# A hybrid encoder block on eight cores: the maps of the delta rule in dead storage, two more stream slots, and ga ahead of wa

### What does this kernel compute?

```python
n = rms_norm(h, g_mix)
b_a, c_a, x_a, qkv, z, beta_f, beta_b, alpha_f, alpha_b, gate_a, gate_dn = split(n @ w_in)
y_a = c_a * dwconv_centred(b_a * x_a, conv_a)
q, k, v = split(silu(dwconv_centred(qkv, conv_qkv)))     # 4 heads of 128, q and k normalised
o = gated_delta_rule(q, k, v, g_f, bt_f) + flip(gated_delta_rule(flip(q), flip(k), flip(v), ...))
y_dn = rms_norm(o, g_dn_norm) * silu(z)
h = h + (sigmoid(gate_a) * (y_a @ w_a_out) + sigmoid(gate_dn) * (y_dn @ w_dn_out)) @ w_o
h = h + square(relu(rms_norm(h, g_ffn) @ w_ff1)) @ w_ff2
h = h + sigmoid(rms_norm(h, g_ple) @ w_ple_gate) * (p @ w_ple_proj)
out = rms_norm(h, g_final)
```

### What does the change do?

Three things are changed together.

First, the maps and the small tiles of the scan move out of `ring_c` and `a_wide` into tiles that nobody reads any more: the four `w_map` into `k_t`, `w_back` into `yx`, the own diagonal into `junk`, the own rows into `h_tok`, `u_back` into `q_conv`, the own queries into `k_t` and `q_sq`, and the step maps into `yx`, `k_t` and `h_tok`. So both slots of `ring_c` and the one of `a_wide` open when the second half of the inverse is done (`trix_s`), a new slot in `z_wide` opens after the last maps, and a new one in `yx` after step 4 of the scan: 17 slots.

Second, since `w_map` now overwrites the keys in `k_t`, `own_qk` runs ahead of the maps; the maps of the own chunk wait for VectorE to have read its bank (`qkd_s`), and `own_q` takes the wait for the maps that `own_qk` had.

Third, the job ga runs ahead of wa, and VectorE multiplies the two when wa is there.

```diff
-for _w, _n in (("wa", 2), ("ga", 2), ("gd", 2), ...
+for _w, _n in (("ga", 2), ("wa", 2), ("gd", 2), ...
...
-    for step in (("maps", 0), ("maps", OWN_MAPS), ("maps", 1), ("own_qk",), ("rows",), ("maps", 2), ("own_q",),
+    for step in (("own_qk",), ("maps", 0), ("maps", OWN_MAPS), ("maps", 1), ("rows",), ("maps", 2), ("own_q",),
                  ("maps", 3), ("links", 1), ("links", 2), ("links", 3), ("base", 0)):
...
-SLOTS_A, SLOTS_B, SLOTS_C = 5, 7, 3
+SLOTS_A, SLOTS_B, SLOTS_C = 5, 7, 5
...
-FREE_FROM += [(SCHEDULE.index(("links", NB - 1)), SLOTS_A + SLOTS_B + i, "links") for i in range(SLOTS_C - 1)]
-FREE_FROM += [(SCHEDULE.index(("step", 4)), SLOTS - 1, "scan")]
+FREE_FROM += [(SCHEDULE.index(("cross2", GROUPS - 1)), SLOTS_A + SLOTS_B + i, "inverse") for i in range(3)]
+FREE_FROM += [(SCHEDULE.index(("maps", NB - 1)), SLOTS - 2, "maps"), (SCHEDULE.index(("step", 4)), SLOTS - 1, "scan")]
...
-        a_wide_slot = a_lin
-        own_diag_lin, own_rows_lin = (c_lin[:, i * HP:(i + 1) * HP] for i in (2, 3))
-        w_map = [by_head(c_lin, i) for i in (0, 1, 5, 6)]
-        u_back, w_back = by_head(z_lin[:, A_N:], 0), by_head(c_lin, 4)
-        step_map = [None, *(by_head(a_lin, i) for i in range(4)), *(by_head(yx_lin, NB - 2 + i) for i in range(2))]
-        own_q_lin, own_q = z_lin[:, 0:HP], [by_head(z_lin, d, C) for d in range(DIRS)]
-        own_q_last_lin, own_q_last = z_lin[:, NB * HC:SH * C], by_head(z_lin[:, NB * HC:], 0, C)
+        late_slots = (ring_c[:, 0], ring_c[:, 1], a_lin, z_lin, yx_lin)
...
+        own_diag_lin, own_rows_lin = kept_lin, h_tok[:]
+        w_map = [by_head(k_lin, i) for i in range(NB)]
+        u_back, w_back = by_head(q_conv[:].rearrange("p e h n -> p (e h n)"), 0), by_head(yx_lin, 0)
+        step_map = [None, *(by_head(yx_lin, i) for i in range(4)), by_head(k_lin, 2), by_head(h_tok, 0)]
+        own_q_lin, own_q = k_lin[:, 0:HP], [by_head(k_lin, d, C) for d in range(DIRS)]
+        own_q_last_lin, own_q_last = q_sq[:].rearrange("p h n -> p (h n)"), q_sq[:]
...
-                elif by == "links":
-                    sp.wait_ge(link_s, NB - 1)
-                    sp.wait_ge(oq_s, 1)
+                elif by == "inverse":
+                    sp.wait_ge(trix_s, GROUPS)
+                elif by == "maps":
+                    sp.wait_ge(maps_s, NB + 1)
...
                 elif b == OWN_MAPS:
                     pe.wait_ge(ownx_s, 1)
                     pe.wait_ge(trix_s, GROUPS)
+                    pe.wait_ge(qkd_s, 1)
...
             def own_qk_():
                 pe.wait_ge(qs_s, 1)
                 pe.wait_ge(qsq_s, 1)
-                pe.wait_ge(wmap_s, 2)
+                pe.wait_ge(trix_s, 1)
...
             def own_q_():
                 pe.wait_ge(oqk_s, DIRS)
+                pe.wait_ge(wmap_s, 2)
...
-                if what == "ga":
-                    wait_direct(dve, "ga")
+                if what == "wa":
+                    wait_direct(dve, "wa")
                     V.tensor_tensor(mixed_tok, mixed_tok, sig_tok, ALU.mult).then_inc(gated_s, 1)
```

More of the change, by code:

```diff
@@ L72 @@
 JOBS = [(("q", 0), ("c", 0)), ("halo", ("q", 0)), (("b", 0), ("x", 0)), ("halo", ("b", 0), ("x", 0)), (("z", 0),)]
-for _w, _n in (("wa", 2), ("ga", 2), ("gd", 2), ("pp", 2), ("wd", 2), ("wo", 2), ("f1", D_FF // PW), ("f2", 2), ("pg", 2)):
+for _w, _n in (("ga", 2), ("wa", 2), ("gd", 2), ("pp", 2), ("wd", 2), ("wo", 2), ("f1", D_FF // PW), ("f2", 2), ("pg", 2)):
     JOBS += [((_w, _i), (_w, _i + 1)) for _i in range(0, _n, 2)]
@@ L366, in encoder_block @@
         halo_sb = sb("halo_sb", [P, H, 4])
-        ring_c = sb("ring_c", [P, SLOTS_C - 1, SLAB])
+        ring_c = sb("ring_c", [P, 2, SLAB])
         yx = sb("yx", [P, 2, GROUPS, GB, H, C])
@@ L483, in encoder_block @@
             "ident32_made", "seed_made", "level_made", "decayed_keys_made"))
-        gx_s, coef_s, kdec_s = (by_group(n) for n in ("gates_spread", "factors_spread", "decay_factors"))
+        gx_s = by_group("gates_spread")
         scol_s, trix_s, ownx_s = sem("scan_columns_made"), sem("scan_inverse"), sem("own_inverse")
@@ L521, in slab @@
                 return ring_b[:, r - SLOTS_A]
-            return ring_c[:, r - SLOTS_A - SLOTS_B] if r < SLOTS - 1 else a_wide_slot
+            return late_slots[r - SLOTS_A - SLOTS_B]
         def wait_slab(eng, s):
```

### What did one profiled run look like?

The page is one execution under the profiler, slowest core; times in us unless marked ns, Lnnn a source line. Parts: engine busy times, 40 slices in busy tenths (PEclk is TensorE's granted clock), DMA queues, the critical chain, the costliest instruction groups (busy, mean ns, idle before and its releaser), DMA issues.

```text
span 317.9 us, 5789 instructions; the slowest of 8 cores (307.1 to 317.9 us)
## 1 busy us (share of the span) xinstructions
PE 275.2 (87%) x2482; PEld 170.3 (54%) x2482; DVE 122.9 (39%) x273; ACT 101.7 (32%) x226; POOL 8.7 (3%) x19
## 2 busy tenths in 40 slices
PE   0589999999987999998799999979799999767753
PEld 0588897999963555646536556634333333212212
DVE  0875758598865225142102564222210000000232
ACT  2852759916243142815011301410111110000151
POOL 0000003000010000002200000000000000000000
PEclk9997999999977999999759999999999999999995
DMA  7999340041309999849306699999999999999800
GB/s 185 272 328 334 120 134 1 2 132 55 81 7 296 320 321 343 316 174 324 161 0 264 266 273 281 328 332 347 316 332 337 329 349 337 335 347 343 299 7 33
DMA packets 11402, 74.41 MB, mean 234 GB/s; under 512 B 1264, under 2 KB 1904, under 8 KB 2928
## 3 DMA queue, kind: packets, MB, share of 16 engines
q1 hardware_dynamic: 11376, 74.03, 70.3%
HBM read 73.77 MB, written 0.26 MB: 233 GB/s over the span
## 4 chain that ended last, share of the span: by engine, by line
PE 59%; DMA 14%; DVE 13%; ACT 7%; issue 4%; SPq 1%; DVEq 0%; ACTq 0%
PE dense L1005 28%; DMA ring_b<-stream 10%; PE extra L800 5%; DMA xn<-x_in 4%; PE extra L858 3%; PE dense L732 3%; PE dense L733 2%; PE dense L734 2%; PE extra L904 2%; PE extra L832 2%; PE dense L1021 2%; PE dense L1046 2%; DVE a_wide L1609 1%; ACT junk L1146 1%; PE extra L745 1%
## 5 line engine op out<-in xcount | busy, mean ns | idle before, releaser
L732 PE MATMUL dense<-n_hi,kv_hi 128*128 128x264 f32 x128 | 40.8, 318 | 12.4 <-DVE kv_lo L1383 11.6
L733 PE MATMUL dense<-n_lo,kv_hi 128*128 128x264 f32 x128 | 38.2, 298 | 0.0
L734 PE MATMUL dense<-n_hi,kv_lo 128*128 128x264 f32 x128 | 38.2, 298 | 0.0
L1005 PE MATMUL dense<-ring_b,k_t 128*64 128x512 f32 x96 | 32.7, 597 | 2.5 <-DMA ring_b<-stream 1.4
L732 PEld LDWEIGHTS dense<-n_hi,kv_hi 128*128 128x128 f32 x128 | 26.0, 203 | 13.3 <-DVE kv_lo L1383 11.6
L733 PEld LDWEIGHTS dense<-n_lo,kv_hi 128*128 128x128 f32 x128 | 26.1, 204 | 0.2 <-issue 0.2
L734 PEld LDWEIGHTS dense<-n_hi,kv_lo 128*128 128x128 f32 x128 | 25.9, 203 | 0.0
L1005 PE MATMUL dense<-ring_a,n_own 128*64 128x512 f32 x80 | 25.6, 635 | 0.3 <-ACT conv_t L1279 0.3
L1005 PE MATMUL dense<-ring_a,k_t 128*64 128x512 f32 x72 | 24.8, 594 | 1.0 <-issue 1.0
L1005 PE MATMUL dense<-ring_a,k_tok 128*64 128x512 f32 x48 | 18.7, 599 | 6.3 <-DMA ring_a<-stream 6.3
L1005 PE MATMUL dense<-ring_b,k_tok 128*64 128x512 f32 x56 | 21.8, 596 | 0.0
(11 more groups left out here) (292 smaller groups left out, 447.1 us busy)
## 6 DMA issues: line engine op xcount, KB each, us to landing
ring_b<-stream SPq DMA_DIRECT2D x30, 1024.0 KB, 12.9
ring_a<-stream SPq DMA_DIRECT2D x28, 1024.0 KB, 14.6
ring_c<-stream SPq DMA_DIRECT2D x6, 1024.0 KB, 16.3
xn<-x_in SPq DMA_DIRECT2D x4, 528.0 KB, 10.5
a_wide<-stream SPq DMA_DIRECT2D x2, 1024.0 KB, 16.1
ring_a<-stream SPq DMA_DIRECT2D x2, 512.0 KB, 9.0
masks<-masks_in SPq DMA_DIRECT2D x1, 800.0 KB, 17.2
h_t<-x_own SPq DMA_DIRECT2D x1, 256.0 KB, 17.1
```

The source lines that it names most:

```text
L732: mm(o, kv_hi[:, i % 2, w], n_hi[:, k, t], start=first_k, stop=False)
L733: mm(o, kv_hi[:, i % 2, w], n_lo[:, k, t], start=False, stop=False)
L734: last = mm(o, kv_lo[:, i % 2, w], n_hi[:, k, t], start=False, stop=last_k)
L1005: last = mm(dense[half(e), j % 2, :], x, weights(*at), start=k == 0, stop=last_unit)
```

### What were the times without the change?

| what | value |
|---|---|
| median of 3 runs | 321.68 us (320.12 to 322.52) |
| the profiled execution's own time | 319.72 us |
| its span, slowest core (core 1) | 317.9 us |
| spans of the eight cores | 307.1 to 317.9 us |
| TensorE busy, share of the span | 275.2 us, 87% |
| DMA, mean over the span | 234 GB/s, 74.4 MB |
| longest part of the chain that ended last | TensorE units at L1005 28%, then the stream into `ring_b` 10% |

### What was expected?

The last slab's landing bounds the kernel, through loads waiting for slots. wd's slabs free at 205.2, plus 6.2 and 24 x 3.23, gives 288.9; 14.2 behind makes span 303.1, plus 1.8 makes 304.9 us; range 300 to 312.

### Faster or slower?

Change in run time: -5.2%.

| what | before | after |
|---|---|---|
| time | 321.83 us (320.12 to 322.52, 4 runs) | 307.08 us (305.02 to 312.65, 4 runs) |
| ratio after to before | | 0.948 (0.943 to 0.953) |
| the profiled execution | 319.72 us | 305.02 us |
| its span, slowest core | 317.9 us, core 1 | 303.2 us, core 5 |
| last slab lands, slowest core | 303.67 us | 288.79 us |

The account below looks back on a forecast made before the run.

Parts of the forecast that it names:

- The slots: Weight stream: load 42, not 40, is first to wait for wd's slabs; 24 slabs left instead of 26.
- the slots alone: Slots without TensorE coming earlier at wd: load 66 lands at 298.0, a gain of 5.7 us, time 314.0 us.
- The wait for ya, own_qk and the tiles: Maps: ga ahead of wa removes 3.06 us of wait; moving own_qk (slack 0.6 us) and tiles costs 0.
- The clock: Maps to links, core 1: 29.4 us against 38.5, so 9.1 earlier (3.1 wait, 6.0 clock).
- The sum: Core 1: wd's slabs free at 205.2, load 42 at 211.4, load 66 at 288.9, span 303.1 us.
- Issue to landing: Stream: with an idle queue a slab lands 6.2 us after its issue; used for loads 22 and 42.
- The time of a slab: Stream with a full queue: 3.23 us a slab at 325 GB/s, 3.15 at 333.
- The waits for slabs: TensorE in f2 and pg: waiting falls from 12.6 us by 5.7, to about 7.
- keeps a low clock in the maps: Rival: the clock stays low in some core, only the wait goes; 310.9 us, chance 0.12.
- no new wait: Rival: block 1's maps or own_qk bring a new wait, the clock falls as before; 314.0 us, chance 0.06.
- the early stream: Rival: early transfers run at 260 GB/s, 4.03 us a slab throughout; 338.9 us, chance 0.04.
- become the bound: Rival: TensorE never waits for slabs, needing one every 3.0 us; 298.0 us, chance 0.06.

Follow-up runs that it names:

- the runs with 15 and 18 slots: Changed kernel without its slots in `z_wide` and `yx`: 311.45, 312.65, 313.22 us; changed kernel with one more slot in `v_tok`: 302.04 and 301.79 us.
- The run with the filled wait: Kernel before, with seven extra products nobody reads on TensorE where it waited for `ya`, ahead of wa's first unit: 312.02 us.
- With the idle stretches filled: Changed kernel with an 18th slot in `v_tok` and eleven extra products in TensorE's idle stretches near 87, 97, 196 and 200 us: 300.20 and 300.81 us.

### Why was the prediction right, and where it was off?

**The slots.** Right as a mechanism: 24 slabs are left behind load 42, and the runs with 15 and 18 slots move the last landing by the slab. The 5.7 us for the slots alone (314.0 against a profiled 319.72) came out as 4.3 at best. In that order the wait for `ya` nearly doubled, which I had not seen: I priced that case with the old wait.

**The wait for ya, own_qk and the tiles.** The wait is gone. The maps of block 1 follow without a gap, so the slack of own_qk held. Price 0 was right.

**The clock.** Right: 29.3 us from own_qk to the links against a forecast of 29.4, and full clock in all cores. The run with the filled wait shows that idle time was the cause. What I missed is a new loss just ahead of wd, in six of eight cores. Core 1 has it:

```profile
196.71 1.10 PE L833 MATMUL extra<-own_x,k_t 64*128 64x64 f32 x8 [1.18 <-DVE own_x L1679]
198.43 5.35 PE L1008 MATMUL dense<-ring_b,k_t 128*64 128x512 f32 x16 [0.62 <-issue]
```

wd takes 5.35 us there, in core 5 at full clock 3.65: 1.7 us that the forecast for core 1 did not hold.

**The sum.** The span came out at 303.2, forecast 303.1, but not by the steps as they stood. Three terms were off:

- *The slowest core.* I worked with core 1, whose inverse ended at 139.35. In the profiled execution of the changed kernel core 5 sets the end (in that of 305.35 us core 6). Core 5's loads behind the inverse go out at 141.23, since it ran at 1.2 GHz from 100.2 to 110.5 us, ahead of all that was changed: +1.9 us. Core 1 itself starts own_qk at 136.18; its clock, 0.83 from 85 to 105 us before, is full there now.
- *Issue to landing.* Load 42 took 6.7 us, not 6.2: +0.5.
- *The time of a slab.* Load 42 lands at 213.7 and load 66 at 288.79: 75.1 us for 24 slabs, 3.13 each where I took 3.23: -2.4 us. Half of the 0.10 is the rate, 330 GB/s in the row above, not the 325 of the earlier trace rows; the other half is that loads 42 and 43 go out together (206.98 and 207.35; the next waits until 213.37), so that some of load 43 has been moved when load 42 lands.

These cancel: +1.9 + 0.5 - 2.4 = 0. That is luck, as nothing ties the clock of core 5 near 100 us to the time of a slab. The steps that failed are the core that the sum was worked out for, and the time of a slab, which my range had at 3.15 at its low end. The same error in the time of a slab stands in the hole at load 42: 1.3 us was the forecast, and it is 6.4 - 3.1 = 3.3 in core 5, since load 41 comes 1.5 us sooner than the forecast moved to this core's inverse (206.9 + 1.9), while wd ends as forecast (205.2 + 1.9 = 207.1; measured 206.98). In core 1 alone the forecast was too high: its span is 300.2, not 303.1.

**The waits for slabs.** 5.7 us are left of 12.6, forecast 7. f2's 128 records need 28.1 us and pg's 32 need 7.0; f2 runs from 249.39 to 280.50, pg from 282.86 to 292.61, so 3.0 + 2.7 (2.8 of the 5.7 are idle time that a landing slab ended). The last units, core 5:

```profile
276.85 3.65 PE L1008 MATMUL dense<-ring_b,k_tok 128*64 128x512 f32 x14 [1.54 <-DMA ring_b<-stream]
...
282.86 1.04 PE L1008 MATMUL dense<-ring_b,k_t 128*64 128x512 f32 x2 [1.02 <-issue]
```

**The rivals.** No core keeps a low clock in the maps, no new wait of more than 0.45 us (core 6, behind own_qk) stands there, and the early stream runs at 331 GB/s, not 260: the low rate of before was the start and single loads that waited. TensorE does not become the bound: that wanted slabs every 3.0 us, and all eight cores still wait 2.2 to 3.2 us for slabs behind wd. With 18 slots it nearly does. By the Trainium skill (HBM Reference, Specifications (TRN2)) a core gets about 358 GB/s when both of a domain stream, which as an estimate is 2.93 us a slab; the trace differs: single slices show up to 377 GB/s, but the longest stretch of core 5 without a hole has 330.

### What carries over to other kernels?

A stream that waits for its slots is priced by counting the loads behind the last one that waits: a slot more is one slab less behind it, and for the last landing that held here from 15 to 18 slots. The gain ends where the engine that uses the slabs no longer waits for them. Work that fills a wait can pay even when the wait itself stays, if the idle time costs the clock of what follows. When a forecast goes by the slowest core, ask which core will be the slowest once that one is mended.

### What did the runs show of the hardware that was not expected?

The same idle time does not cost every core its clock. Core 1 and core 5 of the changed kernel stand 2.64 and 2.65 us near 98 us:

```profile
98.45 0.63 PE L764 MATMUL extra<-masks,conv_t 128*128 128x128 f32 x4 [2.64 <-DVE v_tok L1427]
```

```profile
98.71 0.63 PE L764 MATMUL extra<-masks,conv_t 128*128 128x128 f32 x4 [2.65 <-DVE v_tok L1427]
```

Core 1's clock then stays full, where core 5's row in the section on the result has 0.50:

```profile
100.20:110.50 10.30, 10.30 (x170) 6.03 (x170) 3.40 (x5) 2.07 (x5) 0.00 (x0) 1.00 1.01 317
```

Core 5 starts own_qk at 141.08 us, and core 1 at 136.18: 4.9 apart, and 10.3 us at half the clock cost 5.15. What decides between them stays open. With the idle stretches filled no core lost its clock there.

A stretch of idle time as short as 1.18 us, with 0.62 behind it, was followed by a low clock in six cores of the changed kernel; in the kernel before, the same place cost one core its clock.
